# Gate and up products with the weights stationary, and the sample as a 129th column

## The diff under test

The gate and up products swap their sides: a block of 128 by 128 weights is stationary, and the turned activations move, 128 columns of them for chunks 0 to 2, and from chunk 3 on (the fourth) 129, the last being the sample's. The result comes out turned, so that silu and multiply write `hT` directly. The transposes, copies and all but one of VectorE's sample products for gate and up go. Chunks 0 and 1 of the sample stay on TensorE, chunk 2 on VectorE.

```diff
+GU_JOINT = GU_ON_PE + 1
+WITH_S = P + 1
-WARM = (12, 10)
+WARM = (10, 10, 16)
...
+        def gu_sums(n, up):
+            if n < GU_JOINT:
+                return ps[:, GU_BANKS[n % 2], 2 * P * up:2 * P * up + 2 * P].rearrange("p (j q) -> p j q", j=2)
+            return ps[:, GU_PAIRS[n % 2][up], 0:2 * WITH_S].rearrange("p (j q) -> p j q", j=2)
...
-                        last = pe.matmul(ps[:, GU_BANKS[n % 2], :], u2T[:, k], w_gu[n][:, k], start=k == 0, stop=k == KD - 1)
+                        last = pe.matmul(gu_sums(n, m // 2)[:, m % 2], w_gu[n][:, k, m * P:(m + 1) * P], u2T[:, k, 0:gu_width(n)], start=k == 0, stop=k == KD - 1)
...
-                    tt(h_nat[:, n % 2], ps[:, GU_BANKS[n % 2], 256:512], h_silu[:, n % 2], ALU.mult).then_inc(h_ok, 1)
+                    at = slice(0, gu_width(n))
+                    tt(hT[:, 2 * n:2 * n + 2, at], gu_sums(n, 1), h_silu[:, n % 2, :, at], ALU.mult).then_inc(h_ok, 1)
...
-                for n in range(GU_ON_PE, NGU):
-                    vec_mat(acc_gu[:, n % 8], [w_gu[n][:, k] for k in range(KD)], [u2_s[:, k:k + 1] for k in range(KD)], gus_acc)
+                vec_mat(acc_gu, [w_gu[2][:, k] for k in range(KD)], [u2_s[:, k:k + 1] for k in range(KD)], gus_acc)
```

The wait before VectorE's down products becomes one for all eleven chunks of `hT`:

```diff
-                dve.wait_ge(hs_ok, 4)
+                dve.wait_ge(hs_ok, 2)
+                dve.wait_ge(h_ok, NGU)
```

At the start the first partial of the modulation waits only for its own weights, and warm products (128 by 128, results unused) stand behind it and behind its turn:

```diff
-                        pe.wait_ge(x_in[n], 48)
+                        if n:
+                            pe.wait_ge(x_in[n], 48)
+                        else:
+                            pe.wait_ge(first_in, 16)
...
                 partial(0)
+                keep_warm(WARM[1])
                 columns(0)
+                keep_warm(WARM[2])
```

In the decode part the order of TensorE's queue changes, and VectorE's with it:

```diff
-                output(0, 1).then_inc(wo_sum, 1)
-                output_s(0, 0, WOS_CONV_BANKS[0])
-                output_s(0, 1, WOS_CONV_BANKS[1])
...
+                output(0, 1).then_inc(wo_sum, 1)
...
                 score_half(0)
                 pe.wait_ge(mix_attn, 1)
-                for half in range(2):
-                    output(1, half).then_inc(wo_sum, 1)
+                output(1, 0).then_inc(wo_sum, 1)
                 score_half(1)
+                output(1, 1).then_inc(wo_sum, 1)
+                output_s(0, 0, WOS_CONV_BANKS[0])
                 score_half(2)
+                output_s(0, 1, WOS_CONV_BANKS[1])
                 pe.wait_ge(wo_read, 2)
                 partial(16)
                 score_half(3)
                 columns(16)
-                partial(17)
-                gate_rows(16)
                 score_half(4)
-                columns(17)
+                gate_rows(16)
                 score_half(5)
-                gate_rows(17)
                 turn_x1(0)
                 score_half(6)
                 turn_x1(1)
                 score_half(7)
+                partial(17)
...
+                columns(17)
...
+                gate_rows(17)
```

More of the change, by code:

```diff
@@ L233, in build @@
         x_in = [sem(f"x_in{k}") for k in range(KD)]
-        c_in, xo_in, xn_in, small_in, norm_in, late_in, uk_in, pt_in = (sem(n) for n in (
-            "c_in", "xo_in", "xn_in", "small_in", "norm_in", "late_in", "uk_in", "pt_in"))
+        c_in, first_in, xo_in, xn_in, small_in, norm_in, late_in, uk_in, pt_in = (sem(n) for n in (
+            "c_in", "first_in", "xo_in", "xn_in", "small_in", "norm_in", "late_in", "uk_in", "pt_in"))
         const_ok, idx_ok, sum32_ok, cT_ok = sem("const_ok"), sem("idx_ok"), sem("sum32_ok"), sem("cT_ok")
@@ L263, in build @@
             "wos_sum", "wos_out", "wos_turned", "zs_ok", "zs_mean", "zs_dev", "zs_var", "zs_ms", "zs_root", "u2s_ok"))
-        gu_sum, silu_out, h_ok, h_turned, hT_out, gus_acc, gus_turned, gus_silu, hs_ok = (sem(n) for n in (
-            "gu_sum", "silu_out", "h_ok", "h_turned", "hT_out", "gus_acc", "gus_turned", "gus_silu", "hs_ok"))
+        gu_sum, silu_out, h_ok, gus_acc, gus_turned, gus_silu, hs_ok = (sem(n) for n in (
+            "gu_sum", "silu_out", "h_ok", "gus_acc", "gus_turned", "gus_silu", "hs_ok"))
         dn_sum, dns_used, dns_acc, dns_turned, y_ok, ys_ok = (sem(n) for n in (
@@ L325, in scores_of, with gu_width, s_sums @@
             return S_flat[:, at:at + 4 * NQ[kb]].rearrange("p (h q) -> p h q", h=4)
[L327 to L336, removed]
+        def gu_sums(n, up):
+            if n < GU_JOINT:
+                return ps[:, GU_BANKS[n % 2], 2 * P * up:2 * P * up + 2 * P].rearrange("p (j q) -> p j q", j=2)
+            return ps[:, GU_PAIRS[n % 2][up], 0:2 * WITH_S].rearrange("p (j q) -> p j q", j=2)
+        def gu_width(n):
+            return P if n < GU_JOINT else WITH_S
+        def s_sums(n, chunks):
+            return ps[:, 7, 4 * n:4 * (n + chunks)].rearrange("p (n j) -> p n j", j=4)
         def rest_copied(u):
@@ L477, in _ @@
                     row_of_sums(k)
-                    act.wait_ge(x_in[k], 48)
+                    act.wait_ge(x_in[k], 48 if k else 32)
                     act.wait_ge(mod_out, k + 1)
@@ L605, in _ @@
                 modulate_x1(1)
+                row_of_sums(17)
                 def silu(n):
@@ L633, in _, with silu_s @@
                 norm_s(0)
[L635 to L651, removed]
-                    silu(n)
[L653 to L663, removed]
+                def silu_s(n, chunks, turned):
+                    act.wait_ge(turned, 2 if n == 0 else 1)
+                    act.activation(gu_s[:, 2 * n:2 * (n + chunks)].rearrange("p (n j) -> p n j", j=2), s_sums(n, chunks)[:, :, 0:2], ACT.Silu).then_inc(gus_silu, 1)
+                silu(2)
+                for m in range(GU_ON_PE):
+                    act.wait_ge(wos_sum, 5 + m)
+                    act.activation(wo_part[:, m], ps[:, WO_BANKS[m], :], ACT.Copy).then_inc(wos_out, 1)
+                silu_s(0, GU_ON_PE, wos_turned)
+                for n in range(3, NGU):
+                    if n == 5:
+                        silu_s(GU_ON_PE, 1, gus_turned)
+                    silu(n)
                 norm_s(1)
@@ L1043, in _, with gate_up @@
                 score_half(7)
-                def gate_up(n, tiles):
-                    for k in tiles:
-                        if k == 0:
+                partial(17)
+                pe.wait_ge(wos_out, 2)
+                def gate_up(n, eighths):
+                    for step in range(4 * eighths[0], 4 * eighths[-1] + 4):
+                        m, k = divmod(step, KD)
+                        if step == 0:
                             wait_chunk(pe, "gu", n)
                             wait(pe, h_ok, n - 1)
-                        if n == 0:
-                            pe.wait_ge(u2_out, k + 1)
-                        last = pe.matmul(ps[:, GU_BANKS[n % 2], :], u2T[:, k], w_gu[n][:, k], start=k == 0, stop=k == KD - 1)
-                    if KD - 1 in tiles:
+                            if n == 0:
+                                pe.wait_ge(u2_out, KD)
+                            if n == GU_JOINT:
+                                pe.wait_ge(u2s_ok, 2)
+                        last = pe.matmul(gu_sums(n, m // 2)[:, m % 2], w_gu[n][:, k, m * P:(m + 1) * P], u2T[:, k, 0:gu_width(n)], start=k == 0, stop=k == KD - 1)
+                    if eighths[-1] == 7:
                         last.then_inc(gu_sum, 1)
-                gate_up(0, (0, 1, 2))
+                gate_up(0, (0,))
                 pe.wait_ge(j_top, 1)
@@ L1059, in _ @@
                 pe.transpose(ps[0:1, J_BANK, 0:P], top_col[:, 0:1], ident[:]).then_inc(j_turned, 1)
-                gate_up(0, (3, 4))
+                columns(17)
+                gate_up(0, (1, 2))
                 pe.wait_ge(j_rep, 1)
                 pe.matmul(ps[:, J_BANK, 256:257], top_rep[:].rearrange("p i h -> p (i h)"), ones[0:1, 0:1], start=True, stop=True).then_inc(j_col, 1)
-                gate_up(0, (5, 6, 7))
+                gate_up(0, (3,))
+                gate_rows(17)
+                gate_up(0, (4, 5))
                 pe.wait_ge(bc_out, 4)
@@ L1069, in _ @@
                     last.then_inc(p_d_turned, 1)
-                gate_up(1, (0, 1))
+                gate_up(0, (6, 7))
                 pe.wait_ge(pT_d_ok, 2)
@@ L1078, in _ @@
                 last.then_inc(d_weighed, 1)
-                gate_up(1, (2,))
+                gate_up(1, (0,))
                 pe.wait_ge(o_part_ok, 1)
@@ L1091, in _ @@
                 last.then_inc(j_oT, 1)
-                gate_up(1, (5,))
+                gate_up(1, (3,))
                 pe.wait_ge(j_oT_out, 1)
@@ L1098, in _ @@
                 last.then_inc(j_val, 1)
-                gate_up(1, (6, 7))
+                gate_up(1, (4, 5))
                 pe.wait_ge(mix_s_ok, 1)
@@ L1117, in add_partitions @@
                     last.then_inc(done, 1)
[L1119 to L1140, removed]
+                gate_up(1, (6, 7))
                 pe.wait_ge(wos_out, 4)
@@ L1144, in _ @@
                 last.then_inc(wos_turned, 1)
-                gate_up(2, (2,))
+                gate_up(2, (0,))
                 sample_mean(0, 6)
```

(88 more changed lines are left out.)

37 lines of the change are left out of this document (14 added, 23 removed).

## What the kernel has to compute

```python
D_MODEL = 1024
D_FF = -(-8 * D_MODEL // 768) * 256
...
x = layer_norm(ALPHA * x + (1 + g_a) * a, lw['ln1_g'], lw['ln1_b'])
u = x * (1 + sc_f) + sh_f
f = (jax.nn.silu(u @ lw['w_gate']) * (u @ lw['w_up'])) @ lw['w_down']
x = layer_norm(ALPHA * x + (1 + g_f) * f, lw['ln2_g'], lw['ln2_b'])
```

## Where the time went without the edit

| | before |
|---|---|
| time, median of 3 | 382.31 us (380.5 to 382.98) |
| profiled execution, its own time | 380.25 us |
| profiled execution, span of its slowest core | 378.4 us |
| mean granted TensorE clock of that core | 0.964 |
| TensorE busy | 354.4 us (94% of the span) |
| VectorE busy | 202.8 us (54%) |
| ScalarE busy | 75.9 us (20%) |
| TensorE's share of the chain that ended last | 89% |
| gate and up products on TensorE (L1052) | 176 passes, 82.2 us |
| down products on TensorE (L1180) | 132 passes, 38.7 us |
| decode scores (L1003), idle before | 4.3 us |
| first partial (L683), idle before | 3.7 us |

### Profiler output for the unedited kernel

How to read it: one execution, slowest core, us unless ns; L and a number is a source line. 1 busy time by engine, 2 the same in 40 slices (tenths; PEclk the granted TensorE clock), 3 DMA queues, 4 the chain that set the end, 5 groups by cost and what they waited for, 6 DMA issues and landing times.

```text
span 378.4 us, 5815 instructions; the slowest of 8 cores (371.0 to 378.4 us)
## 1 busy us (share of the span) xinstructions
PE 354.4 (94%) x2400; PEld 207.3 (55%) x2400; DVE 202.8 (54%) x426; ACT 75.9 (20%) x179; POOL 32.3 (9%) x47
## 2 busy tenths in 40 slices
PE   5699999999999998999999799999999999999991
PEld 4367655869846454555454355454544444466671
DVE  1012208767823246348455650035888998099955
ACT  1122232623032142210104045012111011210000
POOL 1000002006000006421100000240000000000000
PEclk9599999999999898999999899998999999999998
DMA  6999999999999999647587400372799999957001
GB/s 156 309 317 328 329 318 314 316 297 321 326 334 339 327 348 331 234 171 307 215 293 253 197 2 2 132 226 87 261 308 324 341 352 354 333 197 305 2 0 56
DMA packets 12447, 94.25 MB, mean 249 GB/s; under 512 B 2307, under 2 KB 3972, under 8 KB 7428
## 3 DMA queue, kind: packets, MB, share of 16 engines
q1 hardware_dynamic: 9648, 80.59, 62.6%
q0 software_dynamic: 1472, 11.54, 9.0%
q10 hardware_dynamic: 1300, 1.75, 1.6%
HBM read 93.18 MB, written 0.69 MB: 248 GB/s over the span
## 4 chain that ended last, share of the span: by engine, by line
PE 89%; DVE 4%; DMA 2%; ACT 2%; issue 1%; SPq 0%; DVEq 0%; ACTq 0%
PE ps L1052 21%; PE ps L1180 10%; PE ps L699 9%; PE ps L777 6%; PE ps L683 6%; PE ps L891 4%; PE ps L875 4%; PE ps L1003 4%; PE ps L960 4%; DMA arena_y<-in_w_kv 2%; PE ps L1076 2%; PE ps L695 2%; PE ps L759 1%; PE ps L866 1%; DVE arena_y L1453 1%
## 5 line engine op out<-in xcount | busy, mean ns | idle before, releaser
L1052 PE MATMUL ps<-ring,u_own 128*128 128x512 f32 x176 | 82.2, 611 | 0.0
L1052 PEld LDWEIGHTS ps<-ring,u_own 128*128 128x128 f32 x176 | 32.2, 193 | 36.4 <-issue 36.3
L1267 DVE SCALAR_TENSOR_TENSOR arena_y<-ring,u_s,arena_y 128x512 f32<-128x512 f32 x63 | 47.4, 752 | 2.2
L1180 PE MATMUL ps<-ring,arena_y 128*128 128x256 f32 (+1 forms) x132 | 38.7, 452 | 0.0
L699 PE MATMUL ps<-arena_y,arena_x 128*128 128x288 f32 x128 | 37.3, 436 | 1.3 <-ACT arena_x L480 1.3
L1229 DVE TENSOR_REDUCE mod_tmp<-ps 128x8 f32<-128x32 f32 (+1 forms) x18 | 3.3, 181 | 58.6 <-PE ps L695 58.6
L1180 PEld LDWEIGHTS ps<-ring,arena_y 128*128 128x128 f32 x132 | 24.8, 191 | 11.3 <-issue 9.1
L699 PEld LDWEIGHTS ps<-arena_y,arena_x 128*128 128x128 f32 x128 | 24.0, 201 | 10.6 <-issue 2.7
L683 PE MATMUL ps<-ring,cT 128*32 128x512 f32 (+1 forms) x288 | 25.9, 483 | 3.7 <-DMA arena_y<-in_w_kv 3.7
L1267 DVE SCALAR_TENSOR_TENSOR arena_x<-ring,h_s,arena_x 128x1024 f32<-128x1024 f32 x21 | 27.0, 1285 | 1.1
L777 PE MATMUL ps<-u_own,ring 128*128 128x145 f32 (+1 forms) x192 | 23.9, 284 | 0.0
(11 more groups left out here) (336 smaller groups left out, 409.0 us busy)
## 6 DMA issues: line engine op xcount, KB each, us to landing
ring<-in_w_gu SPq DMA_DIRECT2D x11, 2048.0 KB, 14.7
ring<-in_w_ada SPq DMA_DIRECT2D x10, 2048.0 KB, 23.3
ring<-in_w_dn SPq DMA_DIRECT2D x5, 2048.0 KB, 11.6
ring<-in_w_conv SPq DMA_DIRECT2D x3, 2048.0 KB, 21.6
ring<-in_w_early SPq DMA_DIRECT2D x8, 512.0 KB, 11.7
arena_x<-in_x_cols SPq DMA_DIRECT2D x8, 512.0 KB, 12.3
ring<-in_w_wo SPq DMA_DIRECT2D x2, 2048.0 KB, 13.3
ring<-in_w_cq SPq DMA_DIRECT2D x1, 1536.0 KB, 32.0
```

The lines of the kernel that those rows point to most:

```text
L1052: last = pe.matmul(ps[:, GU_BANKS[n % 2], :], u2T[:, k], w_gu[n][:, k], start=k == 0, stop=k == KD - 1)
L1180: return pe.matmul(ps[:, bank, 0:cols.stop - cols.start], hT[:, j], w_dn[j // 4][:, j % 4, cols], start=j == 0, stop=j == KF - 1)
L1267: last = ts(acc, w, s, None, ALU.mult) if first and j == 0 else stt(acc, w, s, acc, ALU.mult, ALU.add)
```

## A guess before measuring

Gate and up was taken as bound by TensorE's own queue. Gate and up net 1.3 us, start 2.5 us and decode work about 2 us summed to 5.8 us won: 376.5 us, range 371.5 to 381.5.

## Measured

Change in run time: -1.6%.

| | before | after |
|---|---|---|
| time, median | 382.64 us (380.5 to 383.68, 4 executions) | 376.12 us (374.4 to 378.34, 4 executions) |
| profiled execution, its own time | 380.25 us | 375.72 us |
| profiled execution, span of its slowest core | 378.4 us | 373.9 us |
| mean of the eight cores' spans there | 374.8 us | 369.4 us |

The ratio of the times is 0.9842, with a 95% interval of 0.9804 to 0.9879: 1.6% faster. The medians lie 6.5 us apart.

What follows compares the result with a forecast made beforehand.

Steps and rivals of the forecast that it cites:

- the start: TensorE's start: an early partial and warm products keep the clock from halving; ten passes at 0.25 us, 2.5 us saved.
- gate and up: Stage from 222 to 330 us: 7.5 us removed, less slower short passes, one-column passes and VectorE's lateness; net 1.3 us won.
- the decode order: Before the decode scores: splitting the decode work should win about 2 us of 4.3 us of TensorE idle.
- What the turned products remove: TensorE's queue in gate and up: ones products, turns and a wait go, together 7.5 us.
- 3.0, 2.5 and six pairs of turns: Removed: 3.0 us before down, 2.5 us at two earlier ones-product groups; nine turn pairs between chunks, about 0.2 us each.
- What the short passes add: Gate and up: 64 short passes replace sixteen 512-column ones, some 0.35 us more a chunk, 3.9 us over eleven.
- The danger named: Gate and up's short passes run at the 145-column pace, 0.13 us each: 704 take 92 us, not 76; time near 393 us.
- VectorE late for its down sum: Down stage: VectorE's products start some 1.7 us later, behind the last silu and multiply, costing 1.5 us.

## Review

### Why the prediction was right in its sum, and which step of it missed

The time was forecast as 376.5 us and measured as 376.12 us. The sum was right, by luck in part: the 2.5 us of the start were not there, and gate and up won 2.3 us more than forecast.

**The main cause.** The turned products, with the sample as their 129th column, take ones products (products with a tile of ones, which add the sample's partial sums over the partitions), turns and waits out of TensorE's queue in the gate and up stage, and cost little more themselves. With the gate and up part changed and the start and the decode order left as they were, that stage went from 106.8 to 102.4 us; with the new start and decode order in both kernels, from 109.7 to 103.9 us, or from 108.0 and 108.5 us on the two cores whose clock stayed full. 0.8 us of this is paid back in the down stage, where VectorE comes late. The second cause is the decode order: it took 3.4 to 4.1 us out of the stretch before gate and up, and gave 1.3 us back as moved work. Both are needed: by the mean span of undisturbed cores, the turned products alone gave 1.5 us (error 0.9), order and start without them 2.0 us (1.0), and all together 5.6 us (0.7), or 7.0 and 6.4 us with the old start put back (0.7 and 0.8, on two chips). The two parts add up to less than the whole. Each part alone shows costs that the whole shows on fewer cores: the turned products alone, half clock in the decode scores on all four cores, where the kernel before has it on four of eight; the order alone, new waits in the gate and up stage with half clock behind them on two of four. How much each of these takes was not measured.

**What the turned products remove: 7.5 us forecast.** Chunks 4 to 10 took 55.7 us before, of which seven times 6.90 us is products: 7.4 us stood between and behind them. Of the forecast's 7.5 us, 6.7 us belongs to these chunks (3.0, 2.5 and six pairs of turns), so the size was near, a little low. Going by what stood there, the ones products and the turns of their sums took some 4.1 us of this, a wait for the last group 0.7 us, and the turns of the hidden blocks 2.4 us. The larger part thus went because the sample became a column, and the smaller because the result comes out turned; no run separates the two.

**What the short passes add: 3.9 us forecast.** The estimate came from an older product with 129 columns, 64 passes in 7.31 us. Measured: 111.9 ns a pass, 7.16 us a chunk, so 0.26 us more than 6.90 us instead of 0.35 us; 128-column passes in short pieces took up to 117 ns (32 in 3.75 us, from 252.84 to 256.59). The size was about right, a little high: over eleven chunks 2.9 us instead of 3.9 us. The danger named, 130 ns a pass as with 145 columns and 393 us in all, did not come; and its 393 us adds the 16 us of slower passes to a sum that already holds 3.9 us for them, so that it should have been near 389 us.

**VectorE late for its down sum: 1.5 us forecast.** The mechanism is there, the size was 0.60 us of wait and 0.8 us of stage: VectorE starts its chain 1.1 us behind TensorE's first down product, where it was 0.24 us behind, so 0.9 us later and not 1.7. What the forecast did not see is the price on the slowest cores. Behind the wait stand 16 one-column passes, and on two of eight cores the clock then fell to half, for 1.7 and 3.4 us more. The kernel before ran 16 such passes there without a wait and kept its clock on all eight cores. With VectorE's products for the first down chunk moved ahead of the last gate and up chunk the wait was gone, and the down stage took 40.3 us on all six undisturbed cores. The Trainium skill, "TensorE: Matmul & The Clock Gate", section "A second HAM failure mode: psum-queue depth-cycling", tells of a kernel in which TensorE idles for short times between groups of products so often that its clock swings between its two levels. The traces agree in so far as the slowest core ran at 1.2 GHz for 6 us behind 0.60 us of waiting; but behind 16 one-column passes in the gate and up stage two cores of 29 fell to half clock with no wait shown.

**The start: 2.5 us forecast, nothing measured. This is the step that failed.** The forecast read a halved clock at 14 us, ten passes at 0.53 us where 0.26 us was due, and took the difference as won at the end. The clock was indeed kept (1.00 instead of 0.82 to 0.88 up to 28 us, six passes in 1.62 us instead of 3.25). But TensorE then waited 2.09 us at 50 us, ahead of its first products with the next chunk of modulation weights, and these began at the same time in both kernels (52.4 and 52.6 us). With the old start alone put back, the first products behind this part began within 0.2 us of the same time, and the mean span of the undisturbed cores was 0.8 us shorter, with an error of 0.75 us. The loads were already busy 90% or more of the time in every slice but the first up to there; the question to ask was whether the loads would be there for a TensorE that comes earlier.

**The decode order: 2 us forecast.** From the output projection to the first gate and up product it won 3.4 us, 1.3 us of which is moved work: 2.1 us. TensorE of the kernel after there:

```profile
204.12 1.94 PE L987 MATMUL ps<-arena_y,q_rep 32*32 32x256 f32 x58
206.54 0.41 PE L987 MATMUL ps<-arena_y,q_rep 32*32 32x256 f32 x3 [0.48 <-issue]
...
210.59 1.26 PE L987 MATMUL ps<-arena_y,q_rep 32*32 32x256 f32 x33
213.70 0.88 PE L987 MATMUL ps<-arena_y,q_rep 32*32 32x256 f32 x24 [1.85 <-issue]
...
218.12 0.60 PE L680 MATMUL ps<-ident,ada_part 128*128 128x128 f32 x4
...
221.74 1.02 PE L674 MATMUL ps<-ada_part,sum 128*128 128x512 f32 x2
```

The wait of 2.71 us for VectorE became waits of 0.48 and 1.85 us in the middle of scores, and the turns and the ones product at 218.12 and 221.74 are the moved work. The forecast counted waits only; the order is also worth the half clock that the long wait brought on four of eight cores before; after, it came on one of eight, behind a wait of 1.66 us.

So gate and up won 3.6 us where 1.3 us was forecast (4.4 us in the stage less 0.8 us in down; about 0.7 us more was taken out than forecast, the short passes added about 1.0 us less, and VectorE's lateness cost 0.7 us less), the start 0 where 2.5 us was forecast, and the order 2.1 us where 2 us was. These are 5.7 us together, where 5.8 us was forecast. The two errors are of like size and opposite sign, and nothing ties one to the other: that the time came out within 0.4 us is luck.

### What to carry to other kernels

Turning a product so that its result comes out as the next product wants it, and taking a lone row along as one more column, paid here even with four times the passes of a quarter of the width (129 columns for 512); read the price from a row of the same width, not a wider one. A gain ahead of a stage that waits for its loads was lost here, because the loads came no earlier; look for the next load's landing before you count such a gain. And a wait of 0.60 us was followed by up to 3.4 us more of lost time on the slowest cores: move some of the late engine's work before the point, as was done here with 4.7 us of VectorE's.

### What the runs showed of the hardware that was not expected

- In the down stage a wait of only 0.60 us, and behind it 16 one-column passes in 1.95 us, was followed by half clock on 11 of 30 undisturbed cores, for up to 6 us. Such passes there without a wait were not, on 18 of 18 cores.
- In the gate and up stage 16 such passes were followed by half clock on 9 of 19 cores with a wait of 0.16 to 1.5 us near them, and on 2 of 29 without: there the clock fell to 0.50 behind no wait that the trace shows.
- With the clock full, float32 passes with new weights each time took 111.9 ns for 129 columns, 130 ns for 145 and 431 ns for 512: 0.87, 0.90 and 0.84 ns a column. A new load of weights for every pass of 129 columns cost little: 0.87 ns a column against 0.84 where passes are 512 columns wide.
